# Order of key tiles and size of weight transfers in a decoder step on eight cores

**Profile.** One profiled execution on the slowest core, in us unless ns is written; L12 is line 12 of the kernel. 1 busy time (PEld: TensorE's weight loads), 2 busy tenths in 40 slices (PEclk: granted clock), 3 DMA queues, 4 the chain that ended last, 5 costly groups with the idle time before them and its releaser, 6 DMA issues.

```text
span 796.9 us, 10783 instructions; the slowest of 8 cores (790.8 to 796.9 us)
## 1 busy us (share of the span) xinstructions
PE 632.2 (79%) x4990; PEld 358.8 (45%) x4990; DVE 88.6 (11%) x201; ACT 60.1 (8%) x142; POOL 15.8 (2%) x30
## 2 busy tenths in 40 slices
PE   8969999999999999776776676667656776576685
PEld 6636766666766655332333333333323333333332
DVE  2441121212212201100000000000000000000002
ACT  4211010100000101000100000000000000000011
POOL 2300000000000000000000000000000000000000
PEclk9979999999999999999889989989999999998898
DMA  8999999999999999999999999999999999999993
GB/s 263 340 343 338 331 337 329 344 329 338 340 345 342 328 295 331 343 341 337 337 342 344 342 341 345 343 342 346 342 343 342 342 345 342 346 338 344 340 344 110
DMA packets 29445, 264.07 MB, mean 331 GB/s; under 512 B 3519, under 2 KB 3751, under 8 KB 6490
## 3 DMA queue, kind: packets, MB, share of 16 engines
q1 hardware_dynamic: 27765, 259.11, 95.8%
q0 software_dynamic: 1376, 4.02, 1.5%
q10 hardware_dynamic: 261, 0.26, 0.1%
HBM read 262.04 MB, written 1.34 MB: 331 GB/s over the span
## 4 chain that ended last, share of the span: by engine, by line
DMA 57%; PE 41%; SPq 0%; issue 0%; ACT 0%; DVE 0%; DVEq 0%
DMA weights_raw<-in_w_all 55%; PE banks L988 40%; DMA area<-in_xT 2%; PE banks L991 1%; SPq L406 0%; SPq L409 0%; DVE y L785 0%; ACT y L654 0%; ACT x_in L664 0%; ACT y L645 0%; DVE resid L940 0%; ACT rms L504 0%; ACT rms L503 0%; DVE rms L690 0%; DVE rms L689 0%
## 5 line engine op out<-in xcount | busy, mean ns | idle before, releaser
L988 PE MATMUL banks<-weights_raw,area 128*40 128x256 f32 x2368 | 305.5, 413 | 142.7 <-DMA weights_raw<-in_w_all 142.6
L988 PEld LDWEIGHTS banks<-weights_raw,area 128*40 128x40 f32 x2368 | 148.4, 126 | 292.8 <-DMA weights_raw<-in_w_all 179.2
L988 PE MATMUL banks<-weights_raw,x_in 128*40 128x256 f32 (+2 forms) x1024 | 133.1, 429 | 7.1 <-DMA weights_raw<-in_w_all 6.2
L988 PE MATMUL banks<-x_in,weights_raw 128*128 128x264 f32 x384 | 90.5, 394 | 3.4 <-ACT x_in L664 1.9
L988 PEld LDWEIGHTS banks<-x_in,weights_raw 128*128 128x128 f32 x384 | 72.9, 193 | 19.7 <-ACT x_in L664 2.8
L988 PEld LDWEIGHTS banks<-weights_raw,x_in 128*40 128x40 f32 (+2 forms) x1024 | 56.2, 116 | 51.8 <-issue 11.1
L890 DVE SCALAR_TENSOR_TENSOR y<-banks,rms,y 104x256 f32<-104x256 f32 x11 | 5.3, 484 | 369.9 <-PE banks L988 369.9
L988 PE MATMUL banks<-weights_raw,y 128*32 128x128 f32 (+1 forms) x448 | 27.9, 318 | 0.0
L988 PEld LDWEIGHTS banks<-weights_raw,y 128*32 128x32 f32 x448 | 17.7, 110 | 14.7 <-issue 9.4
L618 ACT ACTIVATE y<-banks,rms 104x256 f32<-104x256 f32 x11 | 5.2, 474 | 190.4 <-PE banks L988 190.4
L988 PE MATMUL banks<-weights_raw,fox_in 128*40 128x256 f32 x128 | 14.8, 381 | 2.9 <-DMA weights_raw<-in_w_all 2.9
(11 more groups left out here) (221 smaller groups left out, 215.6 us busy)
## 6 DMA issues: line engine op xcount, KB each, us to landing
weights_raw<-in_w_all SPq DMA_DIRECT2D x62, 2048.0 KB, 20.7
weights_raw<-in_w_all SPq DMA_DIRECT2D x87, 1024.0 KB, 19.0
weights_raw<-in_w_turn SPq DMA_DIRECT2D x30, 1024.0 KB, 17.7
area<-in_xT SPq DMA_DIRECT2D x4, 528.0 KB, 10.1
weights_raw<-in_w_turn SPq DMA_DIRECT2D x4, 512.0 KB, 11.6
rules<-in_rules SPq DMA_DIRECT2D x1, 544.5 KB, 16.2
area<-in_state_gla POOLq DMA_DIRECT2D x1, 512.0 KB, 9.7
out_state_s<-area POOLq DMA_DIRECT2D x1, 512.0 KB, 9.2
```

Of the source, the lines that this page charges most:

```text
L988: return pe.matmul(out, lhsT, rhs, start=start, stop=stop, skip_group_check=True)
```

**Starting point.**

- time, median of 3 runs: 798.73 us
- time of the profiled execution: 798.81 us
- its span, slowest core (core 7): 796.9 us
- spans of the 8 cores: 790.8 to 796.9 us
- PE busy: 632.2 us (79%)
- PEld busy: 358.8 us (45%)
- DVE busy: 88.6 us (11%)
- ACT busy: 60.1 us (8%)
- DMA: 264.07 MB, mean 331 GB/s

**Computes.**

```python
D_MODEL = 2048; SEQ = 256; DEC_BATCH = 8; DEC_SEQ = 8; D_FF = 5632

def branch_inputs(x, g_attn, w_in, ...):
    z = rmsnorm(x, g_attn) @ w_in
    gq, gk, gv, gr, ga1, fq, fk, fv, ff, gate_a, gate_b = jnp.split(z, offs, axis=-1)
    ...

def layer_tail(x, o_gla, gr, o_fox, gate_a, gate_b, g_gla_norm, w_pa, w_pb, w_o, g_ffn, w_gate, w_up, w_down):
    ...
    merged = jax.nn.sigmoid(gate_a) * (o_gla @ w_pa) + jax.nn.sigmoid(gate_b) * (o_fox @ w_pb)
    x = x + merged @ w_o
    h = rmsnorm(x, g_ffn)
    return x + (jax.nn.silu(h @ w_gate) * (h @ w_up)) @ w_down
```

**Change tried.** In `plan()` the third key now comes after 4 blocks instead of 18, the fourth after 10 more; the blocks ahead of the first GLA values, the gaps between the later keys and the blocks around the FoX values are dealt out anew. `AT_QK` now also waits for the positions of the first block job and of the token turns. `transfers()` makes pairs of units (1 MB) of all units but the first four and the last two, in the FFN too. x lies in DRAM as four contiguous quarters instead of one array from which four slices of columns are read.

```diff
-    blocks(18)
+    blocks(4)
     key(2)
-    blocks(8)
+    blocks(10)
     key(3)
-    blocks(16)
+    blocks(24)
     values("gv", 0)
     key(4)
+    blocks(4)
+    values("gv", 1)
     blocks(6)
-    values("gv", 1)
-    blocks(4)
-    for n, after in zip(range(5, KEYS), (8, 6, 8, 6, 8, 8, 0)):
+    for n, after in zip(range(5, KEYS), (8, 6, 8, 8, 8, 8, 16)):
         key(n)
         blocks(after)
-    left = list(own)
-    units += left[:-8]
     for g in range(GROUPS):
         values("fv", g)
-    units += left[-8:]
+    units += list(own)
...
-        n = 4 if AT_FFN <= u < UNITS - 16 else 2
+        n = 2
...
-AT_QK = KEY_END[GH - 1] + 1
+AT_QK = max(KEY_END[GH - 1] + 1, JOB_END[J_GQ] + 4, AT_TOK + 8)
...
-                sp.dma_start(x_raw[:, 4 * u:4 * u + 4, :], xT[:, 4 * u:4 * u + 4, :]).then_inc(on[f"x_landed_{u}"], 16)
+                sp.dma_start(x_raw[:, 4 * u:4 * u + 4, :], xT[u]).then_inc(on[f"x_landed_{u}"], 16)
...
-            "xT": x.reshape(T, KT, P).transpose(2, 1, 0),
+            "xT": x.reshape(T, 4, KT // 4, P).transpose(1, 3, 2, 0),
```

**Estimate beforehand.** The prediction took the kernel as bound by its stream of weights through the DMA engines. It counted only 2 us gained from the earlier key tiles, 798.7 - 2 = 796.7 us, with a range of 790 to 803 us.

**After the run.** Run time went up by 0.52%.

The changed kernel takes 804.01 us (median) against 799.22 us in the same set of runs: ratio 1.0052, 95% interval 1.0037 to 1.0067, so about 4 us slower. The prediction was 796.7 us in a range of 790 to 803 us.

What follows compares the result with a forecast made beforehand.

Steps and rivals of the forecast that it cites:

- The failed step: FFN: transfers of 2 MB become 1 MB, which already ran at the FFN's 344 GB/s between 40 and 60 us; counted as nothing.
- the ring keeps many of them queued: FFN: reason given for counting nothing for 1 MB transfers; many stay queued, as landing takes 19 us.
- The order of the key tiles: 60 to 220 us: earlier key tiles shrink TensorE's later backlog, so DMA rate rises; estimate 3.4 us, 2 us counted.
- The drop in the rate between 280 and 300 us: Hole at 295 GB/s costing 2.8 us; claimed to stay, as FoX values still follow 16 blocks behind the last key.
- x in contiguous stretches: Load of x: four contiguous stretches keep a partition's rows at 4,224 bytes; under 0.5 us.
- strongest way to slower: FFN: 1 MB transfers lower the rate to 338 GB/s, adding 7 us; 805 us with no start gain; no separate chance.

**Why the prediction was wrong.**

The prediction was 796.7 us, 2 us less than before; the kernel became 0.5% slower (ratio 1.0052, 1.0037 to 1.0067).

**What made the kernel slower: the rows of the FFN's transfers.** The change cut the FFN's transfers from 2 to 1 MB, and with them the rows that a packet carries from 16 to 8 KB. From the end of the output projection to the end of the FFN the kernel took 405.1 us before and 409.0 us after (means of eight cores). With 2 MB transfers put back into the changed kernel it was 403.7 us; with 1 MB transfers alone in the old kernel, 409.4 us; with 512 KB transfers, rows of 4 KB, 417.7 us; and with 2 MB transfers that read two rows of 8 KB, 410.2 us. The last one settles that shorter rows cost this time even where the transfers stay as large and as few. The DMA was busy 0.99 to 1.00 on every core in each, at 342 to 344 GB/s with 16 KB rows, 337 to 341 with 8 KB and 331 to 332 with 4 KB. Rows of 8 KB for 16 KB added 7,936 packets, 496 on each of 16 engines: 4.0 us / 496 = 8 ns a packet (the other comparisons, of 4.3 to 5.3 us, give 9 to 11 ns). Rows of 4 KB added 15,872 more, 992 on each: (417.7 - 409.4) us / 992 = 8.4 ns.

The times of single packets in the traces show the same directly. Between 400 and 760 us, over all eight cores, the commonest time of a packet was 611 ns at 16 KB, 309 ns at 8 KB and 159 ns at 4 KB. Twice 309 is 7 ns more than 611, and twice 159 is 9 ns more than 309: a packet has a fixed part of 7 to 9 ns. A transfer has a small part too, one packet of 4 bytes on each engine, 9 ns long; 1 MB transfers add 62 of them on each engine, an estimate of 0.6 us, which these runs cannot tell from nothing.

The Trainium skill, "DMA: Bandwidth & Descriptors", section "Why small descriptors are slow (HBM only)", names a fixed overhead for each packet, of about 3 cycles. This case agrees that there is a fixed cost per packet. The 8 ns come from the runs above, and no run here tells what they consist of.

**The failed step.** The prediction counted nothing for the FFN because 1 MB transfers "already ran at 344 GB/s between 40 and 60 us, the rate of the FFN". That was one stretch of 20 us on one core, and slices of 20 us scatter from 326 to 348 GB/s between neighbours in the FFN of the page after. Nor was it a stretch of 1 MB transfers alone. By DMA queue (packets, MB, share of the engines' time), about a quarter of it on the slowest core went through a second queue, in packets of mostly 4 KB:

```profile
q1 hardware_dynamic: 717, 5.24, 75.6%
q0 software_dynamic: 493, 1.63, 24.0%
```

The same trace had a warning on longer stretches: from 40 to 240 us, with 1 MB transfers, the eight cores moved 337 to 340 GB/s, and from 400 to 760 us, with 2 MB transfers, 342 to 344 GB/s. That is 1 to 2% less, and one per cent of 400 us is the 4 us that were missed. It was no proof, as the earlier stretch has other work in it, and from 240 to 260 us all eight cores reached 343 to 344 GB/s with 1 MB transfers. The prediction's reason, "the ring keeps many of them queued", was beside the point: the DMA was busy 1.00 with either size, and each packet still took its fixed part.

**The order of the key tiles: 2 us expected, none found.** Two tiles of keys come earlier, and the prediction counted on TensorE to have less work left over later, so that the DMA would move more. The first came true only a little: between 60 and 220 us TensorE stood idle for 1.4 us, where it had been 0.3 us before (means of eight cores). The rate did not rise with it: from 40 to 240 us, 335 to 339 GB/s after against 337 to 340 before. Part of the backlog had only moved: from 100 to 120 us the rate fell from 335 to 325 GB/s, with TensorE busy all the time and the DMA 0.91 to 0.99. The output projection ended 0.8 us earlier in the changed kernel and 0.7 us later when only the FFN's transfers were put back. The term was also too large because its ceiling was again the 344 GB/s of one short stretch. With 8 KB rows the DMA made 340 GB/s over the whole FFN; as an estimate from that, (340 - 338) / 340 of 200 us, 1.2 us, is what this stage had to give. That the rows also set the rate ahead of the FFN was not shown: with 16 KB rows in that stage too, the kernel became 2.3% slower (part of it the low clock of four cores), and on two cores at the clock of before this stage ended 4 and 8 us later, as the DMA stood idle while TensorE freed places four at a time.

**What held, and what held in part.** The drop in the rate between 280 and 300 us was said to stay. It became smaller: from 260 to 300 us the eight cores moved 321 GB/s on average before and 331 GB/s after, an estimate of 1.2 us gained, which the losses elsewhere took up. x in contiguous stretches shows nothing: TensorE begins to wait for weights at 24.4 instead of 24.6 us. The prediction's strongest way to slower had the right effect, a lower FFN rate with 1 MB transfers, though not the reason, the rows; it allowed 7 us, and 4 us came. The stated range ended at 803 us, short of the 805 us of that rival (798.7 + 7 is 805.7), and the kernel took 804.0 us.

**What to carry to other kernels.**

On a stream that keeps the DMA engines busy throughout, count packets before transfers: even long rows still have a price, here 1% of the FFN time from 16 to 8 KB and 2% from 8 to 4 KB, and 2 MB transfers without longer rows bought nothing (410.2 us against 409.4 us). Read a rate from the longest stretch and from all cores, and see what else moved in it, since the effect in question is smaller than the scatter of 20 us slices. Where TensorE was the slower side, the same 2 MB transfers hurt: the DMA stood idle for 10% of 40 us on one core, as places in the ring came free too coarsely. So choose the size stage by stage, as the kernel before did.

**What the runs showed of the hardware that was not expected.**

Splitting each 2 MB transfer into two of 64 partitions, with the same rows, took the FFN's rate from 343 GB/s to 219 to 230 GB/s on six of the eight cores, and to 264 and 288 GB/s on the other two, with the engines shown as busy throughout, and the kernel from about 799 to 1,014.9 us. The Trainium skill, "SBUF — State Buffer", section "Door 1: The DMA port swizzle (why `[64,N]` ≈ `[32,N]`)", says that 64 neighbouring partitions reach half of the 16 ports and gives about 218 GB/s as their limit. The rates of the six cores lie close to it; the other two lie above it, and no run here tells why.

TensorE's clock went with the length of its waits, and with transfers to all partitions that means with their size, not with their rows or the kernel's time. From 400 to 760 us the mean granted clock was 0.88 to 0.92 of the 2.4 GHz level with 2 MB transfers, of 16 or of 8 KB rows, and the longest wait for weights 3.2 to 4.8 us, by core. With 1 MB transfers the longest wait was 2.0 to 3.0 us and the clock 0.97 to 1.00. With 1 MB transfers to half of the partitions the longest wait was 5.9 to 7.7 us and the clock 0.75 to 0.86. No run changed the waits alone. TensorE's busy time in that stretch fell from 254 to 226 us on core 4, and the kernel still got slower, as TensorE waits for the weights in either case (on the slowest core 116 us of that stretch before, 132 us after).
